# Reordering the next chunk's front inside the tail of a mixer chunk: latents, gelu, keys and the value group of the conv branch

## The chip, the cores and the metric
One Trainium2 chip, 8 cores, the same program on each core with its own sequence of the batch. The metric is the device time of the slowest core in microseconds.

## The reference, cut to what matters
Two layers, each: half a SwiGLU, a hybrid mixer, half a SwiGLU; the width is 1024, the sequence 2048. The change is in the mixer alone:

```python
proj = h @ w_in + b_in                                  # pa | pb | pc | gates
xa  = causal_depthwise_conv(pa[:512], 4 taps)           # branch one
y_a = (rg_lru(xa) * gelu(pa[512:])) @ lru_w_out
cq, ckv, kpe = split(pb)                                # branch two
y_b = attention(rms_norm(cq) @ w_uq, rms_norm(ckv) @ w_ukv, rope(kpe)) @ w_o
c   = pc[:512] * sigmoid(pc[512:])                      # branch three
y_c = silu(layer_norm(causal_depthwise_conv(c, 31 taps))) @ w_pw + b_pw
out = (sig(g0) * y_a + sig(g1) * y_b + sig(g2) * y_c) @ w_out
# rg_lru: a = exp(log_a), u = sqrt(1 - a^2) * (i * x), h_t = a h_(t-1) + u
```

## The kernel before
Activations lie transposed in SBUF, features on partitions, tokens along the free axis. The sequence is cut into four chunks (`tg` 0 to 3) of TC = 512 tokens, and the code calls a chunk `c` and the one after it `n`. Each engine has one program, a list written out by hand in the order in which it runs; engines meet at semaphores only, and every wait in the code names the engine, the operation and its label. An engine runs its list strictly in that order, so an operation whose wait is late holds all that is behind it.

A mixer runs `pe_first` (the front of chunk 0), and then for each chunk `pe_attend` (scores and values) and `pe_tail`. ScalarE and VectorE have the same three parts (`act_first`, `act_attend`, `act_tail`, `dve_first`, ...). The tail of a chunk holds the three output branches: for each of eight output tiles `gate(br, o)` (8 matmuls, sigmoid on ScalarE) and `out(br, o)` (4 matmuls), multiplied and added on VectorE (`add_b`, `add_c`), and then the output projection. Between them lies the front of the next chunk:

- `pe_lat`: latents ckv, cq and the rope part kpe; ScalarE moves them to SBUF and squares them, TensorE sums the squares (`pe_lat_ss`), VectorE transposes the sums, ScalarE takes the root, VectorE the reciprocal, spreads it by a transpose and multiplies (`dve_lat`). `pe_kv` makes keys and values from ckv, `pe_q` the queries from cq. The latents' tiles in SBUF are later those of the recurrence.
- `pe_xa(j)`, j = 0 to 3: two groups, xa (moved by `act_xa_in`, convolved by `dve_xa` with 4 taps) and ga (gelu). The ga group has a fixed PSUM bank, 6 + j % 2, so that pair 2, 3 needs the gelu of pair 0, 1. All other groups go round a ring of six banks (`pe_group`): each waits until the group six before it has been read.
- the recurrence in two pairs: cast to bf16 (`act_cast`), `pe_gates`, two tanhs, two exponentials and a root (`act_gate_pair`), gelu (`act_gelu_pair`), and on VectorE ix, u, scan and m.
- `pe_conv_in(j)`: value and gate of branch three, taken by `act_conv_in` (a copy with bias, and a sigmoid).

The 31-tap convolution of branch three takes 124 operations of VectorE (`dve_taps`) a chunk; `some_taps(n)` draws the next n of them wherever the list has room, and `some_taps(124)` in the tail draws the rest. Behind them follow the layer norm (two sums on TensorE, transposes on VectorE, silu on ScalarE) and branch three's outputs. VectorE makes the normalised input of the next chunk in `steps`, two tiles behind each `add_b` of outputs 0 to 3.

GpSimd issues the weight loads, four buffers deep, in the order of `loads`: a load waits until the load four before it has been used. It also spreads the rope keys (`keys`, L303) and copies the halo of the convolution. `act_table` runs a one-element activation so that a function table is loaded ahead of need.

## Time and profile before

| | us |
|---|---|
| median of 3 runs | 3773.91 (3768.41 to 4170.31) |
| the profiled execution, its time | 3776.83 |
| its span, slowest core | 3775.3 |
| TensorE busy, share of the span | 3299.9, 87% |
| VectorE busy | 1875.5, 50% |
| ScalarE busy | 1367.5, 36% |
| mixer of layer 0, from its first latents to its last output | about 509 to 1414 |
| mixer of layer 1 | about 2363 to 3267 |

All eight cores do the same work; their spans were 3753.8 to 3775.3 us. Times below are of core 1, the slowest. In the rows, PE is TensorE, DVE VectorE, ACT ScalarE and POOL GpSimd. A row of a timeline is: start, duration, engine, line of the code, operation, output and input tiles, count; in brackets the idle time of the engine before it and what ended it.

### The profile page before, as it was taken

Reading aid. Unit: us, or ns where it says so; the run is one execution under the profiler, and the core shown is the slowest. Engines: PE = TensorE matmul, PEld = TensorE weight load, DVE = VectorE, ACT = ScalarE, POOL = GpSimd, SP = SyncE. Lnnn points to the kernel's source line nnn. Section 1 sums busy time; section 2 is a strip of 40 time slices with the busy share of each in tenths; the row PEclk is TensorE's granted clock in tenths of the full one; section 3 lists DMA queues with packets and bytes.
Section 4 is the critical chain, followed back from the end, with each engine's and each line's share of the span. In section 5 each row is a group of like instructions: output and inputs, shape, how many; then the busy total and the mean of one; then the engine's idle time right before and its main releaser. Section 6 shows DMA issues by size and latency. Waiting matters only on the chain.

```text
span 3775.3 us, 45880 instructions; the slowest of 8 cores (3753.8 to 3775.3 us)
## 1 busy us (share of the span) xinstructions
PE 3299.9 (87%) x14920; PEld 1446.1 (38%) x14920; DVE 1875.5 (50%) x2868; ACT 1367.5 (36%) x2123; POOL 416.9 (11%) x693
## 2 busy tenths in 40 slices
PE   6999977588786889999999999675878878999998
PEld 2444433233332334444444444232333333344443
DVE  3222227877786882131211312478888768522213
ACT  2111126455575751111111111554656558311111
POOL 0010010311101010000000001112011110100000
PEclk9999988899898999999999999897989989999998
DMA  7554454576645466444444545553556552744545
GB/s 160 86 89 83 76 96 69 82 133 98 101 93 84 90 98 115 70 76 79 65 81 76 93 78 87 89 84 65 119 96 133 98 90 54 141 78 65 81 72 130
DMA packets 108757, 344.61 MB, mean 91 GB/s; under 512 B 11760, under 2 KB 12016, under 8 KB 106480
## 3 DMA queue, kind: packets, MB, share of 16 engines
q0 software_dynamic: 92736, 286.89, 48.3%
q1 hardware_dynamic: 15792, 54.80, 4.2%
q8 instruction: 128, 2.10, 0.2%
q14 instruction: 101, 0.83, 0.1%
HBM read 602.28 MB, written 26.21 MB: 166 GB/s over the span
## 4 chain that ended last, share of the span: by engine, by line
PE 71%; issue 10%; DVE 9%; ACT 6%; DMA 3%; DVEq 0%; POOL 0%; ACTq 0%; SPq 0%; POOLq 0%
PE ps L470 49%; PE ps L554 16%; DVE acc L1280 3%; PE ps L683 2%; PE ps L664 2%; ACT pt L1032 1%; PE ps L526 1%; DMA wp<-winC 1%; DVE x L1155 1%; ACT pt L795 1%; DMA x<-xT 1%; ACT x L952 1%; ACT x L950 1%; DVE arena L1449 0%; DVE g L1446 0%
## 5 line engine op out<-in xcount | busy, mean ns | idle before, releaser
L470 PE MATMUL ps<-arena,wp 128*128 128x512 bf16 x6080 | 1326.8, 380 | 5.1 <-DVE arena L1155 4.9
L470 PEld LDWEIGHTS ps<-arena,wp 128*128 128x128 bf16 x6080 | 595.2, 98 | 724.4 <-issue 10.2
L1180 DVE TENSOR_TENSOR arena<-g,ps 128x512 bf16<-128x512 f32 x352 | 242.2, 688 | 929.4 <-PE ps L470 907.3
L1280 DVE SCALAR_TENSOR_TENSOR acc<-cb,svecs,acc 128x512 f32<-128x512 f32 x928 | 637.1, 743 | 0.8
L554 PE MATMUL ps<-arena,wp 128*128 128x512 bf16 x2816 | 619.0, 381 | 0.0
L837 ACT ACTIVATE g<-ps 128x512 f32<-128x512 f32 x352 | 210.2, 597 | 973.3 <-PE ps L470 967.5
L470 PE MATMUL ps<-x,wp 128*128 128x512 bf16 (+1 forms) x1536 | 374.2, 389 | 66.2 <-ACT x L964 41.2
L470 PE MATMUL ps<-hm,wp 128*128 128x512 bf16 (+1 forms) x1472 | 360.0, 398 | 63.7 <-ACT x L964 41.2
L554 PEld LDWEIGHTS ps<-arena,wp 128*128 128x128 bf16 x2816 | 276.7, 98 | 336.2 <-issue 8.5
L1192 DVE SCALAR_TENSOR_TENSOR x<-ps,x 128x512 f32<-128x512 f32 x128 | 88.4, 691 | 448.1 <-PE ps L554 448.1
L1032 ACT ACTIVATE pt<-ps 128x1024 bf16<-128x1024 f32 x320 | 261.2, 908 | 9.7 <-PE ps L664 6.7
L470 PEld LDWEIGHTS ps<-x,wp 128*128 128x128 bf16 (+1 forms) x1536 | 151.1, 100 | 265.5 <-issue 103.5
L470 PEld LDWEIGHTS ps<-hm,wp 128*128 128x128 bf16 (+1 forms) x1472 | 147.8, 102 | 259.2 <-issue 107.7
L683 PE MATMUL ps<-pt,arena 128*128 128x512 bf16 (+3 forms) x640 | 176.0, 358 | 75.8 <-ACT pt L1032 72.5
L289 POOL DMA_DIRECT2D wp<-wgb x192 | 101.3, 528 | 1120.1 <-PE ps L470 1118.8
L1050 ACT ACTIVATE g<-ps,svecs 128x512 f32<-128x512 f32 x192 | 130.0, 686 | 228.5 <-PE ps L470 217.6
L795 ACT ACTIVATE pt<-x 128x512 bf16<-128x512 f32 x264 | 148.1, 618 | 176.1 <-PE ps L526 103.8
L470 PE MATMUL ps<-mo,wp 128*128 128x512 bf16 x704 | 179.9, 383 | 24.7 <-DVE cc L1327 21.3
L289 POOL DMA_DIRECT2D wp<-w_a x152 | 80.5, 530 | 873.5 <-PE ps L470 601.7
L289 POOL DMA_DIRECT2D wp<-w_b x152 | 80.2, 528 | 854.8 <-PE ps L470 572.8
L526 PE MATMUL ps<-pt,ones_bf 128*128 128x512 bf16 x224 | 74.6, 412 | 55.4 <-ACT pt L795 51.7
L683 PEld LDWEIGHTS ps<-pt,arena 128*128 128x128 bf16 x640 | 48.5, 99 | 167.9 <-issue 151.9
(134 smaller groups left out, 2424.5 us busy)
## 6 DMA issues: line engine op xcount, KB each, us to landing
wp<-wgb POOLq DMA_DIRECT2D x192, 384.0 KB, 5.9
wp<-w_a POOLq DMA_DIRECT2D x88, 512.0 KB, 5.2
wp<-w_b POOLq DMA_DIRECT2D x88, 512.0 KB, 5.2
wp<-w_a POOLq DMA_DIRECT2D x64, 352.0 KB, 4.5
wp<-w_b POOLq DMA_DIRECT2D x64, 352.0 KB, 4.6
wp<-winA POOLq DMA_DIRECT2D x32, 512.0 KB, 8.1
wp<-winC POOLq DMA_DIRECT2D x32, 512.0 KB, 6.9
wp<-wout POOLq DMA_DIRECT2D x32, 512.0 KB, 7.4
```

Of the source, the lines that this page charges most:

```text
L289: G.e.dma_start(out=dst, in_=src).then_inc(*self.w[n % 4].up(name, 16))
L470: mm = P.e.matmul(ps[0:M, :], lhsT=lhs[k], rhs=rhs[k], start=(k == 0), stop=(k == n - 1))
L526: P.e.matmul(self.psum[b], lhsT=self.ones_bf[:, :], rhs=self.sq[n % 4], start=(k == 0), stop=(k == 7)).then_inc(*s.p_sq.up((nid, tg, k)))
L554: mm = P.e.matmul(self.psum[banks[tc]], lhsT=wv[:, i, :], rhs=self.mid[:, f, tc * TC:(tc + 1) * TC], start=(f == 0), stop=(f == NFC - 1))
L683: mm = P.e.matmul(pO[:, q0:512], lhsT=self.V[:, kb, h // 2, 64 * (h % 2):64 * (h % 2) + 128], rhs=self.pt[t][:, col:col + 512 - q0], start ...
L795: A.e.activation(out=self.sq[n % 4], in_=src, func=AF.Square).then_inc(*s.a_sq.up(label))
L837: A.e.activation(out=self.g[n % 3][:, :], in_=self.psum[self.bank[(F, f, tc, "g")]], func=AF.Silu).then_inc(*s.a_sg.up((F, f, tc)))
L1032: A.e.activation(out=self.pt[n % 3][:, 0:w], in_=self.pair[n % 3][:, 0:w], func=AF.Exp, scale=SCALE).then_inc(*s.a_pt.up((c, h, i)))
L1050: A.e.activation(out=self.g[i % 3][:, :], in_=self.ps((c, "g", br, o)), func=AF.Sigmoid, bias=self.vcol(l, "b_G", br * 8 + o)).then_inc(*s ...
L1180: V.e.tensor_tensor(out=self.mid[:, f, tc * TC:(tc + 1) * TC], in0=self.g[n % 3][:, :], in1=self.psum[self.bank[(F, f, tc, "u")]], op=ALU. ...
L1192: V.e.scalar_tensor_tensor(out=xo, in0=self.psum[self.bank[(F, o, tc)]], scalar=0.5, in1=xo, op0=ALU.mult, op1=ALU.add).then_inc(*s.v_x.up ...
L1280: V.e.scalar_tensor_tensor(out=(self.cc[:, j, :] if tap == 30 else acc[:, 0:TC]), in0=cb[:, tap:tap + TC], scalar=self.vcol(l, "dw_w", 31 ...
```

## The change
- **TensorE.** In a tail, `pe_lat`, the first two `pe_xa` and the sums of squares come behind output 3 of branch two instead of output 5. `pe_kv` moves from ahead of the gates of pair 0, 1 to behind the third and fourth `pe_xa`. `pe_conv_in` is cut in two, and the value group of j = 0 goes ahead of the first three outputs of branch three. In the front of chunk 0 the conv groups of j = 0, 1 go ahead of the gates, and `pe_kv` behind the second pair.
- **ScalarE.** Gelu of a pair goes ahead of its tanhs, and writes a tile of its own (`ge_tile`) instead of the recurrence's, with no wait for u. Both latent roots stand together, the casts ahead of them. Keys and values move behind the tanhs, the exponentials behind those. The conv gate is tanh of half the argument instead of sigmoid. The state copy leaves.
- **VectorE.** `dve_lat_sums` takes both transposes of sums right behind `dve_xa`, the second into the input tile of the recurrence's convolution. `add_b` of outputs 0 to 3 has no tap; 4 to 7 come behind the next chunk's `dve_xa`, each with three taps ahead of it and one inside. `dve_lat` has no taps between its steps. 14 taps stand between ix and u, and the state is copied here ahead of m. The conv product is (1 + t) times half the value.
- **GpSimd and SP.** The loads follow the new order; `keys` comes behind the load of gate 5 instead of gate 7. SP loses the wait for the last state copy.
- v16 shares the tile of r16; cq and ckv have different columns in it.

```diff
-            for part in ("lat", ("A", 0), ("A", 1), "kv", ("A", 2), ("A", 3), ("C", 0), ("C", 1), ("C", 2), ("C", 3), "q"):
+            for part in ("lat", ("A", 0), ("A", 1), ("C", 0), ("C", 1), ("A", 2), ("A", 3), "kv", ("C", 2), ("C", 3), "q"):
...
-                    upto(("gb", c, 1, 7))
+                    upto(("gb", c, 1, 5))
                     keys(nx)
...
 # pe_tail
-        for o in range(6):
+        for o in range(4):
             gate(1, o)
             out(1, o)
         if n is not None:
...
             self.pe_xa(P, n, 0)
             self.pe_xa(P, n, 1)
             self.pe_lat_ss(P, n)
-        for o in range(6, 8):
+        for o in range(4, 8):
             gate(1, o)
             out(1, o)
         if n is not None:
-            self.pe_kv(P, n)
             self.pe_gates(P, n, 0)
             self.pe_gates(P, n, 1)
             self.pe_xa(P, n, 2)
             self.pe_xa(P, n, 3)
+            self.pe_kv(P, n)
...
         for o in range(3):
             gate(2, o)
+        if n is not None:
+            self.pe_conv_v(P, n, 0)
         P.wait_ge(s.a_cs, (c, 3))
         for o in range(3):
             out(2, o)
         for o in range(3, 8):
             if n is not None and o < 7:
-                self.pe_conv_in(P, n, o - 3)
+                if o > 3:
+                    self.pe_conv_v(P, n, o - 3)
+                self.pe_conv_g(P, n, o - 3)
...
 # act_tail
-        for o in range(6, 8):
+        for o in range(4, 8):
             gate(1, o)
+            if n is not None and o == 6:
+                self.act_cast(A, n, 0)
+                self.act_cast(A, n, 1)
         if n is not None:
             self.act_lat_roots(A, n)
-            self.act_kv(A, n)
-            self.act_gate_pair(A, n, (0, 1))
-            self.act_gelu_pair(A, n, (0, 1))
+            self.act_table(A, AF.Gelu_apprx_tanh)
+            self.act_gelu(A, n, (0, 1))
             self.act_xa_in(A, n, 2)
             self.act_xa_in(A, n, 3)
+            self.act_tanh(A, n, (0, 1))
+            self.act_kv(A, n)
+            self.act_exps(A, n, (0, 1))
...
+    def act_pair_1(self, A, c):
+        self.act_table(A, AF.Gelu_apprx_tanh)
+        self.act_gelu(A, c, (2, 3))
+        self.act_tanh(A, c, (2, 3))
+        self.act_exps(A, c, (2, 3))
...
 # act_first, new order behind the latent roots
+        self.act_table(A, AF.Gelu_apprx_tanh)
+        self.act_gelu(A, c, (0, 1))
+        self.act_conv_in(A, c, 0)
+        self.act_cast(A, c, 0)
+        self.act_cast(A, c, 1)
+        self.act_conv_in(A, c, 1)
         self.act_xa_in(A, c, 2)
         self.act_xa_in(A, c, 3)
+        self.act_tanh(A, c, (0, 1))
+        self.act_kv(A, c)
+        self.act_conv_in(A, c, 2)
+        self.act_conv_in(A, c, 3)
+        self.act_exps(A, c, (0, 1))
         self.act_cast(A, c, 2)
         self.act_cast(A, c, 3)
+        self.act_pair_1(A, c)
...
+    def dve_lat_sums(self, V, c):
+
+        s = self
+        V.wait_ge(s.p_sq, ("ckv", c, 1))
+        V.wait_ge(*V.mine)
+        V.e.transpose(out=self.rstd, in_=self.ps(("ss", "ckv", c))).then_inc(*s.v_lat.up(("ckv", c, "tr")))
+        V.wait_ge(s.p_sq, ("cq", c, 2))
+        V.e.transpose(out=self.tin[c[0]][0][:, 0:TC], in_=self.ps(("ss", "cq", c))).then_inc(*s.v_lat.up(("cq", c, "tr")))
...
 # dve_tail
         next(steps)
-        for o in range(6):
-            add_b(o)
-            if o < 4:
-                next(steps)
-                next(steps)
-            else:
-                self.some_taps(2)
+        for o in range(4):
+            add_b(o, 0)
+            next(steps)
+            next(steps)
         if n is not None:
             self.dve_kpe(V, n)
             self.dve_xa(V, n, (0, 1))
+            self.dve_lat_sums(V, n)
         else:
             next(steps)
-        add_b(6)
-        add_b(7)
+        for o in range(4, 8):
+            self.some_taps(3)
+            add_b(o, 1)
         if n is not None:
             self.dve_lat(V, n)
-            self.some_taps(10)
             self.dve_ix(V, n, (0, 1))
-            self.some_taps(6)
+            self.some_taps(14)
             self.dve_u(V, n, (0, 1))
             self.dve_scan(V, n, (0, 1))
-            self.some_taps(4)
             self.dve_m(V, n, (0, 1))
         self.some_taps(124)
```

## Rows read from the trace of the kernel before

**Rows 1.** Busy time by stage: stretch, length, PE, PEld, DVE, ACT, POOL, clock, DMA

```profile
631.00:822.00 191.00, 141.33 (x595) 59.11 (x595) 153.38 (x238) 88.19 (x142) 43.49 (x46) 0.87 0.63 98
865.00:1038.00 173.00, 141.50 (x596) 59.60 (x595) 133.88 (x208) 87.09 (x140) 26.00 (x46) 0.90 0.69 108
1095.00:1268.00 173.00, 138.81 (x591) 58.37 (x590) 118.71 (x184) 85.76 (x138) 26.40 (x47) 0.91 0.68 105
```

**Rows 2.** Timeline of TensorE, tail of chunk 1, layer 0

```profile
900.21 1.89 PE L470 MATMUL ps<-x,wp 128*128 128x512 bf16 x8 [0.45 <-DMA wp<-wgb]
...
906.57 17.65 PE L470 MATMUL ps<-hm,wp 128*128 128x512 bf16 x80 [1.02 <-DVE hm L1155]
...
941.13 3.57 PE L470 MATMUL ps<-q,wp 128*128 128x512 bf16 x8 [10.26 <-DVE q L1317]
...
961.08 8.20 PE L470 MATMUL ps<-hm,wp 128*128 128x512 bf16 x24 [10.30 <-ACT x L964]
...
980.52 4.44 PE L470 MATMUL ps<-cc,wp 128*128 128x512 bf16 x12 [4.05 <-ACT cc L1087]
...
993.19 5.30 PE L470 MATMUL ps<-hm,wp 128*128 128x512 bf16 x16 [2.19 <-DMA wp<-winC]
```

**Rows 3.** Timeline of VectorE, same tail; L1280 is a tap

```profile
893.37 0.69 DVE L1446 TENSOR_TENSOR g<-g,ps 128x512 f32<-128x512 f32 x1 [0.82 <-ACT g L1050]
...
894.64 0.68 DVE L1449 TENSOR_TENSOR arena<-arena,g 128x512 f32<-128x512 f32 x1
...
917.31 0.74 DVE L1295 SCALAR_TENSOR_TENSOR x<-ps,svecs,x 32x512 f32<-32x512 f32 x1 [4.73 <-PE ps L470]
...
931.45 0.69 DVE L1446 TENSOR_TENSOR g<-g,ps 128x512 f32<-128x512 f32 x1
...
947.28 6.71 DVE L1280 SCALAR_TENSOR_TENSOR acc<-cb,svecs,acc 128x512 f32<-128x512 f32 x10
...
966.50 1.41 DVE L1280 SCALAR_TENSOR_TENSOR cc<-cb,svecs,acc 128x512 bf16<-128x512 f32 x2
970.32 0.72 DVE L1481 STREAM_TRANSPOSE acc<-ps 128x512 f32<-128x512 f32 x1 [2.42 <-PE ps L743]
...
982.49 0.75 DVE L1516 SCALAR_TENSOR_TENSOR g<-ps,svecs,g 128x512 f32<-128x512 f32 x1 [3.13 <-PE ps L470]
983.35 0.69 DVE L1519 TENSOR_TENSOR x<-arena,g 128x512 bf16<-128x512 f32 x1
```

**Rows 4.** Timeline of TensorE, tail of chunk 0: the layer norm's first sum and gates

```profile
755.61 1.25 PE L743 MATMUL ps<-cc,ones_bf 128*128 128x512 bf16 x2 [17.78 <-DVE cc L1280]
...
758.36 5.51 PE L470 MATMUL ps<-hm,wp 128*128 128x512 bf16 x24
```

**Rows 5.** Timelines of TensorE and VectorE, tail of chunk 2: latents, first layer-norm transpose

```profile
1136.51 17.65 PE L470 MATMUL ps<-x,wp 128*128 128x512 bf16 x80 [1.62 <-DVE x L1155]
...
1199.64 0.72 DVE L1481 STREAM_TRANSPOSE acc<-ps 128x512 f32<-128x512 f32 x1 [6.45 <-PE ps L743]
```

**Rows 6.** Timeline of ScalarE, tail of chunk 1

```profile
942.24 4.91 ACT L983 ACTIVATE arena<-ps 64x512 bf16<-64x512 f32 x8
947.17 2.07 ACT L986 ACTIVATE arena<-ps 128x512 bf16<-128x512 f32 x4
...
950.55 0.69 ACT L944 ACTIVATE x<-ps,small 128x512 f32<-128x512 f32 x1
...
952.85 0.83 ACT L950 ACTIVATE x<-x,small 128x512 f32<-128x512 f32 x1
...
956.22 1.28 ACT L955 ACT_TABLE_LOAD   x1
957.51 1.33 ACT L955 ACTIVATE x<-x,small 128x512 f32<-128x512 f32 x2
...
1015.05 0.69 ACT L1050 ACTIVATE g<-ps,svecs 128x512 f32<-128x512 f32 x1 [1.38 <-PE ps L470]
```

**Rows 7.** Timeline of VectorE, front of chunk 0: its first queries

```profile
606.07 2.47 DVE L1327 TENSOR_TENSOR cc<-ps,x 128x512 bf16<-128x512 f32 x4
```

More of the change, by code:

```diff
@@ L634, in pe_first @@
         self.pe_lat_ss(P, c)
-        self.pe_kv(P, c)
+        for j in range(2):
+            self.pe_conv_v(P, c, j)
+            self.pe_conv_g(P, c, j)
         self.pe_gates(P, c, 0)
@@ L639, in pe_first @@
         self.pe_xa(P, c, 3)
-        for j in range(4):
-            self.pe_conv_in(P, c, j)
+        self.pe_kv(P, c)
+        for j in range(2, 4):
+            self.pe_conv_v(P, c, j)
+            self.pe_conv_g(P, c, j)
         self.pe_gates(P, c, 2)
@@ L895, in act_xa_in @@
             A.wait_ge(s.v_lru, (c, j - 2, "xa"))
+            A.wait_ge(s.a_rt, ("cq", c))
         elif tg > 0:
@@ L1308, in dve_lat @@
         for what, n, out in (("ckv", 2, self.ckvn), ("cq", 3, self.cqn)):
[L1309 to L1311 removed]
+            V.wait_ge(s.a_rt, (what, c))
+            r = self.r16_at((what, c))
+            V.e.reciprocal(out=self.r16[:, r + 1, :], in_=self.r16[:, r, :]).then_inc(*s.v_lat.up())
+            V.wait_ge(*V.mine)
+            V.e.transpose(out=self.rstd, in_=self.r16[:, r + 1, :].unsqueeze(2).broadcast_to([128, 16, 32])).then_inc(*s.v_lat.up((what, c, "rstd")))
             if tg > 0:
@@ L1338, in dve_first @@
         self.dve_xa(V, c, (2, 3))
-        for j in range(4):
-            self.dve_conv_in(V, c, j)
         self.taps = self.dve_taps(V, c)
@@ L1404, in dve_m @@
         for j in js:
+            V.wait_ge(s.v_lru, (c, j, "scan"))
+            V.e.tensor_copy(out=self.state[:, j:j + 1], in_=self.lru_tile(c, j, 0)[:, TC - 1:TC]).then_inc(*s.v_lru.up((c, j, "state")))
+        for j in js:
             V.wait_ge(s.a_lru, (c, j, "ge"))
-            V.wait_ge(s.a_lru, (c, j, "state"))
-            V.wait_ge(s.v_lru, (c, j, "scan"))
-            V.e.tensor_tensor(out=self.m_a[:, j, :], in0=self.lru_tile(c, j, 1), in1=self.lru_tile(c, j, 0), op=ALU.mult).then_inc(*s.v_lru.up((c, j, "m")))
+            V.wait_ge(s.a_lru, (c, j, "cast"))
+            V.e.tensor_tensor(out=self.m_a[:, j, :], in0=self.ge_tile(c, j), in1=self.lru_tile(c, j, 0), op=ALU.mult).then_inc(*s.v_lru.up((c, j, "m")))
     def some_taps(self, n):
@@ L1440, in dve_tail, with add_b @@
                 self.some_taps(2)
-        def add_b(o):
+        def add_b(o, taps):
             g = self.g[(8 + o) % 3][:, :]
```

109 lines of the change are left out of this document (57 added, 52 removed).

## The prediction, made before the changed kernel had run

> **What bounds the kernel now.** I read the table of stages first, then the lines of each engine in order of time. Only the two mixer stages differ, some 905 us each (509 to 1414 us and 2363 to 3267 us); layer 1 repeats layer 0 to within a few tenths, so every sum below is for layer 0, taken twice. Within a mixer the change touches the first chunk's front (509 to 610 us) and three tails, those of chunks 0, 1 and 2, which carry the next chunk's front. In the tails TensorE is busy for 141 of 191, 141 of 173 and 139 of 173 us [rows 1]; the loss is in a few waits. In chunk 1's tail it stands still for 10.26 us before the keys (it waits for VectorE's normalised latent), for 10.30 us before the third pa pair (its fixed bank waits for gelu), for 4.05 us before branch three's outputs and for 2.19 us on a weight transfer; after each of them the next matmuls run part of the way at half the granted clock [rows 2]. The reader must look at VectorE too: it is busy for 153, 134 and 119 us in the three tails [rows 1], and from 931.45 us to the last tap of the 31-tap convolution at 967.9 us it has no gap [rows 3]. The sums for the layer norm begin right behind that tap. So in chunk 1's tail two chains arrive together, TensorE's (three groups ending at 969.3 us [rows 2]) and VectorE's (967.9 us); in chunk 0's tail VectorE alone sets the end, with TensorE waiting 17.78 us for the tap [rows 4]; in chunk 2's tail the taps are done early and VectorE waits 6.45 us for TensorE's layer-norm sum [rows 5]. The question for the change is what it does to VectorE's chain.
>
> **Where the next latents start.** They move ahead from behind output 5 to behind output 3 of branch two. They need the next chunk's normalised input, of which VectorE makes two tiles per `add_b` of outputs 0 to 3, before and after. TensorE would be there at 899.8 us (gate 4 began at 900.21 after 0.45 of idle time [rows 2]). The loop loses its tap: product to sum was 1.27 us with a tap between, and a dependent pair without one stands 0.86 apart with a product of 0.75, so 0.79 with one of 0.69 [rows 3]. That saves 0.48 us four times, 1.9 us. The latents start at 904.65 instead of 906.57, behind an idle time of 4.9 us instead of 1.02. The clock then costs: 12 matmuls took 4.44 us behind 4.05 us of idle time, against 2.6 at 0.216 each (1.8 more), 24 took 8.20 behind 10.30, against 5.2 (3.0 more) [rows 2]. I take 2 us. So the rope projection ends when it did and VectorE starts on it at 917.3 us as before [rows 3]; TensorE gains nothing.
>
> **What VectorE loses.** Between its last input tile (904.3 us) and 917.3 us it now has nothing queued: 13.0 us of idle time against 4.73. The work that filled this stretch, two `add_b` (2 x 1.95) and eight taps (8 x 0.66, from 6.71 for ten [rows 3]), 9.2 us, moves behind the recurrence's input convolution, which ends at 931.4 us as before. The gap between the rope product and that convolution, in which TensorE still makes the xa groups, stays. From 931.4 us: two transposes into the sums (1.4, and 0.2 of waiting), four times three taps, product, tap, sum (4 x 3.85), so `add_b(7)` ends at 948.6; two reciprocals, two transposes and five norms without a tap in their gaps (5.7), so ckv is ready at 951.3 and cq at 954.3. On TensorE, the ring of six banks ties outputs 6 and 7, the recurrence's gate groups and the third and fourth xa groups to those transposes and products; by that it runs dry several times up to 951 us, all in cover, since what comes next waits too: `act_tanh(0, 1)` must have the normalised cq (its tiles are the latents' own), and the keys' first banks are freed by that tanh.
>
> **ScalarE's chain.** Tanh four times from 954.6 (0.57 each: 956.9), keys and values 4.91 + 2.07, to 963.9, then the exponentials (a table load of 1.28 and 4 x 0.81: 968.4), a load with its dummy (1.5) and the two roots (1.33): 971.2 us [rows 6]. Gelu comes early, at 942 us, and no longer holds the fixed banks: that wait, 10.3 us, goes, as does the one for the keys as a wait of its own. On VectorE the two ix products wait for tanh (2 us), 14 taps end at 967.2, and u waits for the roots until 970.7. Then u, scan, two state copies and m (5.3 us) end at 976.0. The latter copies were ScalarE's; 0.2 each.
> A rule that speaks to this chain: the Trainium skill, ScalarE: Activation LUTs, section What ACT_TABLE_LOAD costs, gives about 2.66 us for a switch, drain included. The trace doesn't show the drain: a load began at 956.22 and the root behind it at 957.51, so a switch is 1.3 us [rows 6]. By the page's figure two switches ahead of u would make each tail an estimated 2.8 us longer, the whole 17 more.
>
> **Sum of the tails.** Chunk 1: 42 taps are left when branch two begins (82 of 124 are done, counted from the code), 30 of them come before u, 12 after m: 8 us more, the last tap at about 983.5 instead of 967.9. The first layer-norm transpose was at 970.3 [rows 3] and will be at 984.3: +14.0. Chunk 0: the same chain for VectorE, with 70 taps left instead of 72: last tap +15.6 - 1.3, +14.3. Chunk 2: no tap is left after ix; the first transpose waits for m at 976.0. Before, it came 63.1 us after the latents (1199.64 less 1136.51 [rows 5]), 969.7 on chunk 1's scale: +6.4. Here the saving on TensorE was real (keys end at 960 us, 9 before) and ScalarE's queue takes it back. Three tails: +34.7.
>
> **The rest.** Moving the conv branch's value group ahead of the outputs fills 1.73 of the 4.05 us of idle time, but the next weights (C1) are released by branch three's own output 1, so TensorE comes to them 1.7 earlier and waits 1.7 longer (2.19 to 3.9 in chunk 1): zero, with a cost of up to 1.85 for a slow clock behind a longer wait (16 matmuls in 5.30 against 3.45 [rows 2]) and a gain of up to 1.2 for faster outputs; I take +0.4. At a tail's end gelu goes ahead of tanh; from the last sigmoid (1015.74 [rows 6]) loads of 1.5, 1.28 and 1.5, two gelus, four tanhs, four exponentials and two roots give the roots at 1028.3, just past VectorE's u at 1027.8: +0.4. Each (1 + t) times value is 0.06 us longer, four a chunk: 0.2. So +1 a tail, 3 a layer. POOL issues weights up to gate 5 only, then the key cast (3.6 us, over at about 924), then gate 6, landing at 930 to 931 where TensorE wants it at 930 to 932: nothing, 1 us if late. SP loses a wait that the m behind it covers: nothing. Sharing small tiles costs nothing; the layer norm saves one table load beside other work.
> First chunk: weights for conv come in place of the keys' and land at about 546 to 551 us, covered partly. Conv in the gelu wait is good, but its two conv inputs, the keys' evictions (7.0) and the fourth gate wait ahead of the exponentials, and the second pair begins behind m(0, 1). Adding up as above gives roots at 606.1, u and scan to 609.3, where the queries began at 606.07 [rows 7]: +3.2, from -3 to +9.
>
> Per layer 34.7 + 3 + 3.2 = 40.9, twice 81.8 us. The profiled execution took 3776.8 us (span 3775.3); the median of the three times is 3773.9, 2.9 lower. 3773.9 + 81.8 = **3855.7 us**, 2.2% slower. A measurement of this kernel tells about 2% (75 us) from no change.
>
> **Rivals.** B, the other side: TensorE's order is what counts, and VectorE's taps find room (fewer idle microseconds than I count, or the roots early). It decides when the last tap and m are done by 960 us instead of 983 and 976. TensorE's chain then ends 9 us earlier per tail: six times, 54 us, 3720. For it: both 10.3 us waits end in things that the change moves. Against it: VectorE's gapless stretch [rows 3] and 17.78 us [rows 4].
> A, half the loss: if the clock doesn't fall behind the 4.9 us wait, everything behind it is 2 us earlier, and if the roots come before the 14 taps end, 3.5 earlier in chunks 0 and 1: 6 x 2 + 4 x 3.5 = 26 less, and the first chunk at its low end 12 less: 3818.
> C, more: the layer norm's sums come after 20 us of stillness in two more tails, and gates, value group and outputs run at half the clock: 32 matmuls, up to 6.9 us a tail, with a missed C1 (1.85) also: 3855 + 6 x 6 = 3892. Against it: behind 17.78 us of waiting 24 matmuls took 5.51 us, almost full speed [rows 4].
>
> **How the numbers follow.** Forecast 0.58 (3825 to 3880 by itself), A 0.14, B 0.15, C 0.13. Slower by over 2% is above 3849.4: six tenths of the forecast and C, 0.48; faster by over 2% (below 3698) needs B with more on top, 0.05; within, 0.47. The range leaves out B and the top of C: 3790 to 3895.
>
> **What would show it.** Right: VectorE idle for some 13 us before the rope product in each tail; the last tap 14 to 16 us later in chunks 0 and 1; the gelu wait of TensorE gone; TensorE waiting over 15 us for the tap in chunk 1's tail, none before; in chunk 2's tail the first transpose behind m. The step most likely to be wrong is the start of the latents: if TensorE doesn't wait there for the input tiles, VectorE's gap is smaller and the sum shrinks by the same.

## The result and the profile after

| | before | after |
|---|---|---|
| time, us (median) | 3772.4 | 3842.7 (lowest 3841.5) |
| ratio | | 1.0189, 95% interval 1.0166 to 1.0212 |
| span of the profiled execution, slowest core, us | 3775.3 | 3840.0 |
| spans of the eight cores, us | 3753.8 to 3775.3 | 3812.5 to 3840.0 |
| TensorE busy, us | 3299.9 | 3305.0 |
| VectorE busy, us | 1875.5 | 1880.6 |

The change costs 1.9%, 70 us, against a forecast of 81.8 us (3855.7 us). Executions in which the cores of one die ran at a lower clock than the others are left out of all comparisons. No engine has more to do; the difference is waiting. A table of marks shows where that waiting lies. Each mark is the start of one VectorE instruction: P the first product of branch two's outputs, R the rope product of the next chunk, S the first transpose of the layer norm's sums, Q the first query. The figures are medians over eight cores and two layers, worked out from the timelines, in us:

| stretch | before | after | difference | forecast |
|---|---|---|---|---|
| front of chunk 0, R to Q | 74.75 | 76.74 | +2.0 | +3.2 |
| P to R, each tail | 23.94 | 23.7 to 24.0 | 0 | 0 |
| tail of chunk 0, R to S | 70.97 | 85.01 | +14.0 | +14.3 |
| tail of chunk 1, R to S | 52.68 | 66.88 | +14.2 | +14.0 |
| tail of chunk 2, R to S | 52.51 | 58.12 | +5.6 | +6.4 |
| tails 0, 1, 2, S to Q | 63.56, 63.25, 63.49 | 63.14, 61.89, 60.89 | -0.4, -1.4, -2.6 | +1 each |

The table of stages of the profile after, the same three tails on its slowest core, core 3 (columns as in [rows 1]). The stretches follow the tails, so they are longer than those of before by what the tails gained. TensorE's busy time moves by 3 us at most, VectorE's by 2 to 4. GpSimd's falls from 43.49 to 26.98 us in chunk 0; that is one copy of the convolution's halo, which comes up again in the last section:

```profile
631.00:836.00 205.00, 138.87 (x592) 58.50 (x592) 151.41 (x235) 85.69 (x138) 26.98 (x46) 0.87 0.57 90
879.00:1066.00 187.00, 140.95 (x600) 59.25 (x599) 136.15 (x212) 84.89 (x137) 27.14 (x46) 0.90 0.63 101
1122.00:1300.00 178.00, 141.60 (x603) 58.85 (x602) 122.94 (x194) 86.26 (x138) 26.53 (x47) 0.92 0.63 104
```

TensorE in chunk 1's tail after the change, core 3 (answers to [rows 2]; this core is 14.7 us later here than the one shown before, by the rope product):

```profile
919.72 19.20 PE L469 MATMUL ps<-hm,wp 128*128 128x512 bf16 x80 [4.93 <-DVE hm L1195]
...
947.10 1.89 PE L469 MATMUL ps<-x,wp 128*128 128x512 bf16 x8 [1.51 <-DVE pt L1347]
...
957.95 0.59 PE L469 MATMUL ps<-mo,gw 128*128 128x512 bf16 x1 [3.24 <-DVE g L1502]
958.33 9.81 PE L469 MATMUL ps<-hm,wp 128*128 128x512 bf16 x32
969.50 2.33 PE L469 MATMUL ps<-q,wp 128*128 128x512 bf16 x8 [1.37 <-ACT x L977]
...
997.47 1.25 PE L750 MATMUL ps<-cc,ones_bf 128*128 128x512 bf16 x2 [21.99 <-DVE cc L1318]
...
1000.22 5.93 PE L469 MATMUL ps<-x,wp 128*128 128x512 bf16 x24
1005.99 1.89 PE L469 MATMUL ps<-hm,wp 128*128 128x512 bf16 x8
1009.65 2.92 PE L469 MATMUL ps<-cc,wp 128*128 128x512 bf16 x12 [1.77 <-ACT cc L1128]
...
1018.20 3.34 PE L469 MATMUL ps<-x,wp 128*128 128x512 bf16 x8 [3.90 <-DMA wp<-wgb]
```

The two waits of 10.3 us of [rows 2], for gelu and for the normalised latent, are gone: the third and fourth xa groups run without a gap at 958.33, and the keys wait 1.37 us. In their place stand one wait of 21.99 us for the last tap and several short ones. From the rope product to the layer norm's sums the waits add up to 31.0 us, against 20.8 before; the rest of the longer stretch is mainly the work of outputs 4 and 5, which now lies behind the rope product. VectorE in the same tail (answers to [rows 3]; L1318 is a tap):

```profile
917.96 1.41 DVE L1195 SCALAR_TENSOR_TENSOR hm<-x,svecs,pt 128x512 bf16<-128x512 f32 x2
932.02 0.74 DVE L1333 SCALAR_TENSOR_TENSOR x<-ps,svecs,x 32x512 f32<-32x512 f32 x1 [12.66 <-PE ps L469]
...
962.23 0.68 DVE L1505 TENSOR_TENSOR arena<-arena,g 128x512 f32<-128x512 f32 x1
...
966.50 2.08 DVE L1367 SCALAR_TENSOR_TENSOR mo<-x,svecs,pt 128x512 bf16<-128x512 f32 x3
...
971.81 9.36 DVE L1318 SCALAR_TENSOR_TENSOR acc<-cb,svecs,acc 128x512 f32<-128x512 f32 x14
984.90 1.31 DVE L1442 TENSOR_TENSOR x<-x 128x512 f32<-128x512 f32 x2 [3.73 <-ACT x L993]
...
989.95 6.71 DVE L1318 SCALAR_TENSOR_TENSOR acc<-cb,svecs,acc 128x512 f32<-128x512 f32 x10
996.58 1.41 DVE L1318 SCALAR_TENSOR_TENSOR cc<-cb,svecs,acc 128x512 bf16<-128x512 f32 x2
998.90 0.72 DVE L1534 STREAM_TRANSPOSE acc<-ps 128x512 f32<-128x512 f32 x1 [0.91 <-PE ps L750]
```

The gap to look at is the first, 12.66 us where 4.73 stood. Behind it VectorE still waits 5.9 us for the recurrence's inputs, as it did before, 1.9 us for the tanhs, and 3.73 us for the roots; otherwise it has no gap up to the last tap. ScalarE there shows why u (L1442) waits: the keys (L1007) and values (L1010) go ahead of the exponentials (L987, L989) and the roots (L993):

```profile
970.97 4.91 ACT L1007 ACTIVATE arena<-ps 64x512 bf16<-64x512 f32 x8
975.90 2.07 ACT L1010 ACTIVATE arena<-ps 128x512 bf16<-128x512 f32 x4
977.98 1.28 ACT L987 ACT_TABLE_LOAD   x1
979.28 0.81 ACT L987 ACTIVATE x<-x,small 128x512 f32<-128x512 f32 x1
...
984.03 1.32 ACT L993 ACTIVATE x<-x,small 128x512 f32<-128x512 f32 x2
```

### The profile page after: what moved, and what is told of

Its sections match the earlier page's. It is cut to its first block, busy times and chain, and to the rows that moved or that the text cites. A ratio compares the mean times of both kernels' runs of the same rounds, so it can differ in the third digit from the quotient of the medians.

```text
span 3840.0 us, 45792 instructions; the slowest of 8 cores (3812.5 to 3840.0 us)
## 1 busy us (share of the span) xinstructions
PE 3305.0 (86%) x14920; PEld 1445.4 (38%) x14920; DVE 1880.6 (49%) x2904; ACT 1347.9 (35%) x2091; POOL 390.6 (10%) x693
## 4 chain that ended last, share of the span: by engine, by line
PE 69%; issue 12%; DVE 10%; ACT 6%; DMA 3%; DVEq 0%; POOL 0%; ACTq 0%; SPq 0%; POOLq 0%
PE ps L469 48%; PE ps L553 16%; DVE acc L1318 3%; PE ps L690 2%; PE ps L671 2%; ACT pt L1066 1%; PE ps L525 1%; DMA wp<-wgb 1%; DVE x L1195 1%; DVE g L1502 1%; DMA wp<-winC 1%; ACT pt L806 1%; DMA x<-xT 1%; DVE cb L1549 0%; ACT x L987 0%
## 5 line engine op out<-in xcount | busy, mean ns | idle before, releaser
L1318 DVE SCALAR_TENSOR_TENSOR acc<-cb,svecs,acc 128x512 f32<-128x512 f32 x928 | 634.5, 743 | 0.8
L750 PE MATMUL ps<-cc,ones_bf 128*128 128x512 bf16 x32 | 11.2, 430 | 128.3 <-DVE cc L1318 125.0
```

The costliest lines, as they stand in the source:

```text
L1318: V.e.scalar_tensor_tensor(out=(self.cc[:, j, :] if tap == 30 else acc[:, 0:TC]), in0=cb[:, tap:tap + TC], scalar=self.vcol(l, "dw_w", 31 ...
```

## The experiments

Two theories for the 14 us. **The first (mine):** it is VectorE's own list. 9.2 us of its work moved from ahead of the rope product, most of it from under the latents' matmuls where VectorE had nothing else to do, to a place where everything waits for it, and ScalarE's order puts the keys' and values' evictions ahead of the roots that u waits for. **The rival:** it is TensorE, with its early latents behind a wait, its slow clock behind waits, and the new order of groups; VectorE's wait is only where that shows. Stretches below are R to S of chunks 0, 1, 2 unless said otherwise, as in the table above. Eleven kernels ran, in three groups; the kernel before ran beside each group, and the last group was on a chip on which it took 3793.5 to 3802.1 us.

### Feeding VectorE in the new gap
The changed kernel, with 12 taps in the gap that the early latents open; outputs 4 to 7 have none ahead of them.

```diff
         for o in range(4):
             add_b(o, 0)
...
+        self.some_taps(12)
         if n is not None:
             self.dve_kpe(V, n)
...
         for o in range(4, 8):
-            self.some_taps(3)
+            self.some_taps(0)
             add_b(o, 1)
```

> The changed kernel, but the twelve taps that stand in threes ahead of outputs 4 to 7 of branch two are drawn before the rope product, in the stretch in which VectorE has nothing queued; the same operations, none more. Theory V (the loss is work that VectorE can't do while it stands still ahead of the rope product): the gap of 12.7 us shrinks to about 4.7, and the stretch from rope product to the layer norm's first transpose becomes 12 x 0.66 = 7.9 us shorter in each of the three tails: chunk 0 from 85.0 to 77, chunk 1 from 66.9 to 59, chunk 2 from 58.1 to 50; six tails, 47 us, about 3795. Rival Q (TensorE's longer standstill at the latents' start and its order set the end): those stretches stay, 3843.

Measured: 3797.5, 3795.2 and 3794.0 us, ratio to before 1.0065 (1.0042 to 1.0088); stretches 77.98, 59.43, 50.49. VectorE on core 6, chunk 1:

```profile
915.02 8.03 DVE L1318 SCALAR_TENSOR_TENSOR acc<-cb,svecs,acc 128x512 f32<-128x512 f32 x12
928.52 0.74 DVE L1333 SCALAR_TENSOR_TENSOR x<-ps,svecs,x 32x512 f32<-32x512 f32 x1 [5.47 <-PE ps L469]
```

Twelve taps, 8.03 us of work, cut the idle time from 12.66 to 5.47 us, and the tails shorten by 7.0, 7.5 and 7.6 us, though not one instruction of TensorE was moved. That is what the first theory said, and nearly its size (7.9).

### The latents back behind output 5
The changed kernel, with TensorE's latents, first two xa and sums of squares, ScalarE's part of them, and the order of weights and rope keys on GpSimd, as before; the rest of the change stays. VectorE has its two `add_b` and their taps under the latents again.

```diff
-                    if o == 3:
+                    if o == 5:
                         for part in ("lat", ("A", 0), ("A", 1)):
...
 # pe_tail, act_tail, dve_tail
-        for o in range(4):
+        for o in range(6):
...
-        for o in range(4, 8):
+        for o in range(6, 8):
...
 # dve_tail, in the loop over outputs 0 to 5
-            add_b(o, 0)
-            next(steps)
-            next(steps)
+            add_b(o, 1)
+            if o < 4:
+                next(steps)
+                next(steps)
+            else:
+                self.some_taps(2)
```

> The changed kernel with the next latents back behind output 5 of branch two, with the taps of outputs 0 to 5 as before the change; gelu first, keys later and the value group ahead stay. Theory V: VectorE's gap is 4.7 us again, the last tap comes about 8 us earlier in chunks 0 and 1 and m about 8 earlier in chunk 2, so rope product to first transpose is near 77, 59 and 50 us: 6 x 8 = 48, about 3795. The other parts then cost chunks 0 and 1 some 6 us each against the kernel before (taps behind a wait for the roots) and give 2 in chunk 2. Rival Q2 (the late keys and the exponentials behind them are the loss, not the latents' place): 3835 or more.

Measured: 3783.3 and 3788.4 us; stretches 76.4, 58.1, 50.2, so 8.6, 8.8 and 7.9 us less. It is about what the taps in the gap gave: both put some 8 us of VectorE's work back in the same place. This edit moves TensorE's work too, so by itself it doesn't tell the two theories apart; the one before does. TensorE in chunk 1, core 2:

```profile
910.54 17.65 PE L469 MATMUL ps<-hm,wp 128*128 128x512 bf16 x80 [1.71 <-DVE hm L1195]
...
978.04 1.25 PE L750 MATMUL ps<-cc,ones_bf 128*128 128x512 bf16 x2 [20.99 <-DVE cc L1318]
```

The wait ahead of the latents is 1.71 instead of 4.93 us (before the change 1.02 and 1.62, [rows 2] and [rows 5]), and the 80 matmuls take 17.65 us again instead of 19.20. The move of the latents alone, with all else as before, was not tried. By the code, gate 6 then needs a PSUM bank that VectorE frees only by a transpose that stands behind output 7 in its old list, and the two lists wait for each other. The early transposes (`dve_lat_sums`) are a part that the move needs.

### The exponentials ahead of the keys

```diff
             self.act_tanh(A, n, (0, 1))
-            self.act_kv(A, n)
             self.act_exps(A, n, (0, 1))
+            self.act_kv(A, n)
```

> The changed kernel, in the tails ScalarE takes the exponentials and roots ahead of the eight key and four value evictions instead of behind them. Theory V: VectorE's wait for the roots ahead of u (3.7 us in chunks 0 and 1) goes, those stretches become 3.7 shorter; in chunk 2, where u waited 11.7 us and nothing else was due, about 3 to 5 shorter, then the evictions and the squares behind them are next. Per layer 10 to 12, 3820. If ScalarE's queue were the whole loss (rival): over 5 in each tail, under 3805. If it doesn't matter: 3843.

Measured: 3818.6, 3818.0, 3817.0 and 3814.3 us, ratio 1.0121 (1.0096 to 1.0145); stretches 81.18, 63.04 and 52.50: 3.8, 3.8 and 5.6 less. u's wait of 3.73 us is what went, as VectorE on core 4 shows, chunk 1:

```profile
968.70 9.36 DVE L1318 SCALAR_TENSOR_TENSOR acc<-cb,svecs,acc 128x512 f32<-128x512 f32 x14
977.97 1.29 DVE L1442 TENSOR_TENSOR x<-x 128x512 f32<-128x512 f32 x2
```

In chunk 2 the rear (S to Q) is 3.1 us longer, 64.02 against 60.89, since the squares for the layer norm now stand behind the evictions on ScalarE, so that 2.5 of the 5.6 stay. VectorE's second transpose there waits 3.20 us for TensorE's sum of those squares, where in the changed kernel it waits for nothing.

### The value group back behind the outputs
The changed kernel with `pe_conv_v(P, n, 0)` no longer ahead of branch three's first outputs.

```diff
-        if n is not None:
-            self.pe_conv_v(P, n, 0)
         P.wait_ge(s.a_cs, (c, 3))
...
-                if o > 3:
-                    self.pe_conv_v(P, n, o - 3)
+                self.pe_conv_v(P, n, o - 3)
```

> The changed kernel with the conv branch's value group of j = 0 behind the first three outputs of branch three again. First transpose to first query is 0.4, 1.4 and 2.6 us shorter in the three tails after the change than before it, where I had forecast 1 longer. If the value group is what did it, these 4.4 us per layer come back: about 3852. If it is the clock and the transfers, or the order at the tail's end, 3843.

Measured: 3845.8 and 3840.0 us, ratio 1.0189 (1.0145 to 1.0233), which doesn't tell it from the changed kernel; the 3852 that was expected did not come. The stages tell the two apart: S to Q 62.88, 64.08 and 63.10 us, so 2.2 us longer in chunks 1 and 2 and the same in chunk 0. TensorE on core 7, the outputs behind the layer norm in chunk 1:

```profile
1007.08 4.05 PE L469 MATMUL ps<-cc,wp 128*128 128x512 bf16 x12 [3.17 <-ACT cc L1125]
```

The wait is 3.17 us and the 12 matmuls behind it take 4.05; with the value group in the wait they are 1.77 and 2.92 (1009.65 above), and before the change they were 4.05 and 4.44 [rows 2]. Over all cores and both layers the median of these 12 matmuls in chunk 1 is 4.42 us before the change, 2.92 after it and 4.83 with the group moved back; in chunk 2 it is 4.29, 2.92 and 5.28. So the group fills the wait, and the outputs run nearer to full speed. Part of this goes again in a longer wait for the next weights, 3.90 us at 1018.20 above. In chunk 0 of the changed kernel the outputs often don't run faster (median 4.03 us; 12 in 4.33 behind 2.27 on core 3), and there the group gains nothing.

### Latents back and keys last, together
The two edits above in one kernel: what is left of the change in the tails is gelu first, the early transposes, latent norms without taps, the taps' new places and the value group.

> The changed kernel with the latents back behind output 5 and, in the tails, the keys' and values' evictions behind the exponentials and roots. Theory V adds the two findings: rope product to first layer-norm transpose 76.4 - 3.8 = 72.6, 58.1 - 3.8 = 54.3 and about 47 us in the three tails (before the change 71.0, 52.7, 52.5), the back ends about 1.5 shorter than before in chunks 0 and 1. Per layer about 4 to 6 us faster than the kernel before: 3760 to 3766. If the two overlap (the roots were waited for only because the latents were late), 3783 stays.

Measured: 3764.9 to 3770.7 us in four runs, ratio 0.9988 (0.9971 to 1.0005); stretches 72.57, 54.29 and 44.61. The whole loss is gone. For chunk 1 the parts add up: 66.88 less 8.75 (latents) less 3.84 (keys) is 54.3, and 54.29 was measured; 1.6 us stay against before. In chunk 2 the same parts lead to 7.9 us below before: the gelu wait of TensorE is gone there, and VectorE has no taps left to make up. Not all of TensorE's saving is free even so. Its values still wait 7.03 us for ScalarE's evictions of the keys, and the layer norm's sum stands behind them.

### Feeding VectorE everywhere
The last kernel, with 7 taps more ahead of the rope product and 8 between it and the recurrence's input convolution; none with outputs 6 and 7.

```diff
+        self.some_taps(7)
         if n is not None:
             self.dve_kpe(V, n)
+            self.some_taps(8)
             self.dve_xa(V, n, (0, 1))
...
         for o in range(6, 8):
-            self.some_taps(3)
-            add_b(o, 1)
+            self.some_taps(0)
+            add_b(o, 0)
```

> As the one before, and VectorE is given taps in its two standing gaps: 7 behind add_b(5), 8 between the rope product and the recurrence's input convolution; none ahead of or inside outputs 6 and 7. Theory V: 10 us of idle time filled, so chunk 0's stretch from rope product to transpose is 72.6 - 10 = 62 to 63 us; in chunks 1 and 2 the latents' norms, and with them tanh and the roots, come 5.3 earlier, about 45 us each; per layer some 25 less than the kernel before, about 3725. Rival (TensorE's work, not VectorE's, is next at once): no more than 5 per tail below the run without these taps, over 3740.

Measured: 3729.4 us in one run, where before had 3765.3 to 3776.7; all eight spans between 3709.3 and 3727.8. Stretches 66.0, 47.4 and 39.9: chunk 2 gained 5 us more than expected, chunks 0 and 1 2 to 4 us less.

### The same taps in the kernel before

```diff
+        self.some_taps(7)
         if n is not None:
             self.dve_kpe(V, n)
+            self.some_taps(8)
             self.dve_xa(V, n, (0, 1))
```

> The kernel before the change with 7 taps behind add_b(5) and 8 between rope product and the input convolution, nothing else. Theory V: VectorE alone set the end in chunk 0's tail, whose stretch drops by 10 from 71.0 to about 61; in chunks 1 and 2 TensorE's gelu wait sets it and nothing changes (52.5). Two layers, 20 us: about 3752. If VectorE was not what set chunk 0's end, 3772.

Measured: 3751.5 to 3763.3 us in six runs, ratio 0.9965 (0.9947 to 0.9982); stretches 64.07, 54.51 and 49.38, against 70.97, 52.68 and 52.51. Chunk 0, where VectorE alone set the end [rows 4], gains 6.9 us. Chunk 1 loses 1.8 and chunk 2 gains 3.1, where nothing had been expected. TensorE on core 5 shows why, first chunk 1, then chunk 2:

```profile
928.90 3.57 PE L470 MATMUL ps<-q,wp 128*128 128x512 bf16 x8 [12.89 <-DVE q L1317]
...
948.85 8.02 PE L470 MATMUL ps<-hm,wp 128*128 128x512 bf16 x24 [10.30 <-ACT x L964]
...
1152.23 3.57 PE L470 MATMUL ps<-q,wp 128*128 128x512 bf16 x8 [7.60 <-DVE q L1317]
```

The keys wait 12.89 us in chunk 1, 2.6 more than before, because VectorE's eight taps behind the rope product, 8.73 us long, hold back the latent's norm; in chunk 2 few taps are left, the norm comes earlier, and the wait is 7.60. The gelu wait of 10.30 us behind it stays in both. So in the old order a faster VectorE gains little past chunk 0, as TensorE then waits for gelu; the new order gains in every tail. The two kernels differ in more than gelu and keys, so which part allows it is argued, not shown.

### The same taps with the latents early
The changed kernel with keys last, 19 taps ahead of the rope product, 8 behind it, none with outputs 4 to 7.

```diff
+        self.some_taps(19)
         if n is not None:
             self.dve_kpe(V, n)
+            self.some_taps(8)
             self.dve_xa(V, n, (0, 1))
...
         for o in range(4, 8):
-            self.some_taps(3)
-            add_b(o, 1)
+            self.some_taps(0)
+            add_b(o, 0)
```

> The changed kernel, latents behind output 3 as in the change, with VectorE's gaps filled: 19 taps ahead of the rope product, 8 behind it, none ahead of or inside outputs 4 to 7, and the evictions behind the roots. Theory V: the place of the latents costs nothing once the gap is fed: chunk 0 near 63 us (85.0 - 12.5 - 5.3 - 3.8), chunks 1 and 2 about 3 above the kernel with the latents back, since four products stand ahead of the norms instead of two: 3735. If the early place costs by itself (a slower clock behind the longer wait, four outputs' work in a row behind it), over 3760.

Measured: 3765.9, 3765.6 and 3761.0 us, ratio 0.9982 (0.9967 to 0.9996); stretches 71.2, 52.65 and 44.9. My expectation of 3735 us missed by 30: with 27 taps drawn by the recurrence's input convolution, against 25 in the kernel with late latents, the early place is still 5 us a tail worse. Two things were open: why both fed kernels came out longer than expected in chunks 0 and 1, and what the early place costs by itself. In the fed kernel with late latents, core 5, chunk 1, VectorE shows

```profile
904.16 8.73 DVE L1318 SCALAR_TENSOR_TENSOR acc<-cb,svecs,acc 128x512 f32<-128x512 f32 x8
912.82 0.99 DVE L1415 TENSOR_SCALAR x<-x,svecs 128x512 f32<-128x512 f32 x2
...
931.02 9.36 DVE L1318 SCALAR_TENSOR_TENSOR acc<-cb,svecs,acc 128x512 f32<-128x512 f32 x14
945.33 0.75 DVE L1318 SCALAR_TENSOR_TENSOR acc<-cb,svecs,acc 128x512 f32<-128x512 f32 x1
946.00 1.41 DVE L1318 SCALAR_TENSOR_TENSOR cc<-cb,svecs,acc 128x512 bf16<-128x512 f32 x2
```

and GpSimd, at the same time,

```profile
904.32 4.05 POOL L303 CAST arena<-x 64x4096 bf16<-64x4096 f32 x1 [2.33 <-DVE x L1340]
```

Fourteen taps take 9.36 us (0.67 each), and eight in a row elsewhere take 5.38; these took 8.73. Seen one by one, a single tap holds the whole loss. This line is of the first two of the eight, the shortest, median and longest in ns:

```profile
L1318 DVE SCALAR_TENSOR_TENSOR acc<-cb,svecs,acc x2: 753/2421/4089, 904.2 to 904.8; 128x512 f32<-128x512 f32 x2
```

The tap that began at 904.83 us, behind the start of the cast, took 4.09 us; the six after it took 0.74 each. The three kernels of the last group ask about that.

### Five taps beside the cast
The fed kernel with late latents and 5 taps where 8 stood.

```diff
             self.dve_kpe(V, n)
-            self.some_taps(8)
+            self.some_taps(5)
```

> The version with the latents back behind output 5 and VectorE fed, with five taps instead of eight between the rope product and the recurrence's input convolution; the other three come later, in the last draw of taps. Theory: GpSimd's cast of the rope keys, which starts with that draw and takes 3.6 to 4.1 us, takes VectorE's time almost one for one, so eight taps took 8.73 us instead of about 5.4 and the convolution began 2.2 us after its input was there. Five taps should then take about 6.7 us and the convolution begin 1.9 us earlier: chunks 1 and 2 about 45.5 and 38 us from rope product to the first layer-norm transpose (were 47.4 and 39.9), chunk 0, where the taps set the end, no change (66.1). Time about 3722 us. Rival, the taps in that place are slow for a reason of their own: five take 5.5 us (8.73 x 5/8), the convolution waits for its input, and the stretches come out the same within 0.3 us of the theory's; then only the length of the draw tells the two apart.

Measured: 3756.2, 3756.2 and 3760.4 us, against 3793.5 to 3802.1 for before. VectorE on core 5, chunk 1:

```profile
909.41 6.74 DVE L1318 SCALAR_TENSOR_TENSOR acc<-cb,svecs,acc 128x512 f32<-128x512 f32 x5
916.08 0.99 DVE L1415 TENSOR_SCALAR x<-x,svecs 128x512 f32<-128x512 f32 x2
...
948.60 2.73 DVE L1318 SCALAR_TENSOR_TENSOR acc<-cb,svecs,acc 128x512 f32<-128x512 f32 x4
951.25 1.41 DVE L1318 SCALAR_TENSOR_TENSOR cc<-cb,svecs,acc 128x512 bf16<-128x512 f32 x2
```

Five taps took 6.74 us, 6.7 had been expected, and 5.5 by the rival: the delay is a fixed 3.4 us, not a slowing of every tap. The time is some 40 us below that of the kernel before on the same chip, as with eight taps on the other chip; the 3722 us that was expected was reckoned from the other chip. But the stretches are the same as with eight: 65.84, 47.28 and 39.89. I had expected 1.9 us off chunks 1 and 2, and that was wrong on both: in chunk 1 the last tap still sets the end, so the three taps come back behind m (4 there instead of 1) and cost what the earlier convolution gave; in chunk 2 a single tap is left at the rope product, and there was nothing to gain.

### Half the cast
Eight taps again, and the rope part of the keys written for four of the eight heads (the other four are left out).

```diff
-                G.e.tensor_copy(out=self.K[64:128, :, c[1] * TC:(c[1] + 1) * TC],
-                                in_=self.tmp(l, 6)[64:128, :].unsqueeze(1).broadcast_to([64, 8, TC])).then_inc(*s.g_kpe.up(c))
+                G.e.tensor_copy(out=self.K[64:128, 0:4, c[1] * TC:(c[1] + 1) * TC],
+                                in_=self.tmp(l, 6)[64:128, :].unsqueeze(1).broadcast_to([64, 4, TC])).then_inc(*s.g_kpe.up(c))
```

> The same version with eight taps, but GpSimd casts the rope part of the keys for four of the eight heads only (the rope part of the other four is left out). Theory: if each microsecond of the cast costs VectorE about one, the cast takes about 2 us instead of 4.05, the eight taps 7.0 us instead of 8.73, and the convolution of the recurrence's input starts 1.7 us earlier in every tail; time some 8 to 10 us below the version with the whole cast. Rival, the cast and the taps have nothing to do with each other: eight taps still take 8.73 us and only GpSimd's row gets shorter.

Measured: one time of 3741.6 us. VectorE, then GpSimd, core 5, chunk 1:

```profile
912.79 7.03 DVE L1318 SCALAR_TENSOR_TENSOR acc<-cb,svecs,acc 128x512 f32<-128x512 f32 x8
```

```profile
912.95 2.34 POOL L303 CAST arena<-x 64x2048 bf16<-64x2048 f32 x1 [2.33 <-DVE x L1340]
```

The cast is 1.71 us shorter and the eight taps are 1.70 us shorter: each microsecond of the cast is one that VectorE stands. The stretches are 64.14, 45.59 and 39.90: 1.9 us less in chunks 0 and 1 than with eight taps and the whole cast, 1.7 less than with five, and nothing in chunk 2, where a single tap is left beside the cast, and it takes 0.75 us. The 8 to 10 us that were expected of the time can't be checked, as the whole cast with eight taps ran on another chip. So "in every tail" of my expectation held for two tails of three.

### Three taps, with the latents early
The fed kernel with early latents, with 3 taps where 8 stood and one ahead of each of outputs 4 to 7.

```diff
             self.dve_kpe(V, n)
-            self.some_taps(8)
+            self.some_taps(3)
...
         for o in range(4, 8):
-            self.some_taps(0)
+            self.some_taps(1)
             add_b(o, 0)
```

> The changed kernel's early latents with VectorE fed and keys last, with three taps instead of eight between rope product and input convolution and one tap ahead of each of outputs 4 to 7. Theory: the cast delayed the input convolution by 2.2 us here too, and TensorE waited 4.06 us at gate 6 for the transpose of the latents' sums behind it; with three taps (2.0 + 3.4 us) the convolution starts as soon as its input is there, that wait falls to about 2 us, and the rope-to-transpose stretch is 50.5 to 51 us in chunk 1 and 43 in chunk 2 (were 52.65 and 44.87); chunk 0 about 71. Rival, the early place costs by itself, because four outputs stand in a row between the convolution and the latents' norms: the stretches stay within half a microsecond, as the four taps ahead of the outputs take back what the earlier start gives.

Measured: one time of 3765.6 us; stretches 67.80, 49.24 and 44.88. TensorE on core 5, chunk 1:

```profile
901.67 19.90 PE L469 MATMUL ps<-hm,wp 128*128 128x512 bf16 x80 [4.93 <-DVE hm L1195]
...
929.75 1.89 PE L469 MATMUL ps<-x,wp 128*128 128x512 bf16 x8 [1.51 <-DVE pt L1347]
```

TensorE's wait at gate 6 is 1.51 us where the same core had 4.39 with eight taps (2 expected), and chunks 0 and 1 gain 3.4 us each, more than either theory gave. Chunk 2 doesn't move (44.88; 43 expected), and that tail has no taps beside the cast, so it shows the early place by itself: 44.9 us against 39.9 with the latents late. Where the 5.0 us come from is seen on ScalarE. It copies the fourth xa, and the tanhs follow right behind; in chunk 2 this copy starts, in this kernel and then in the fed kernel with late latents,

```profile
1165.74 0.69 ACT L918 ACTIVATE x<-ps,svecs 128x512 f32<-128x512 f32 x1 [2.21 <-PE ps L469]
```

```profile
1146.14 0.69 ACT L918 ACTIVATE x<-ps,svecs 128x512 f32<-128x512 f32 x1 [2.21 <-PE ps L469]
```

28.3 us behind the rope product here and 23.3 there: 5.0 us later, while VectorE's norms, with four outputs ahead of them instead of two, end only 4.0 later. With the latents early, TensorE makes two outputs more (24 matmuls, 5.2 us at 0.216 each) between the rope product and that xa, and its latents don't reach the rope product sooner. So where VectorE has no taps left, TensorE's order sets the end, which is the rival's mechanism; in the changed kernel VectorE's list was longer still and hid it. In chunks 0 and 1 of this kernel the early place costs 1.8 us.

## Why the prediction was right, and which terms were off

**The bound.** The forecast rested on VectorE's chain setting the end of the tails. Right: 21.99 us of waiting for the tap in chunk 1 and, in the same place in chunk 0, 40.54 us, where 17.78 stood [rows 4]. TensorE in chunk 0, core 3:

```profile
769.76 1.25 PE L750 MATMUL ps<-cc,ones_bf 128*128 128x512 bf16 x2 [40.54 <-DVE cc L1318]
...
772.51 5.45 PE L469 MATMUL ps<-hm,wp 128*128 128x512 bf16 x24
```

**Start of the latents.** An idle time of 4.9 us was forecast, and the row shows 4.93; the slow clock behind it was taken at 2 us, and 80 matmuls took 19.20 us against 17.65, 1.55 more. P to R is the same within 0.3 us, as forecast: TensorE gains nothing. It was named as the step most likely to be wrong. Rival A, half the loss, wanted no slow clock behind this wait and the roots ahead of the 14 taps' end; the clock fell, u waited 3.73 us for the roots, and A falls.

**VectorE's chain.** Put on the scale of before by the rope product (14.7 us off), core 3 shows, forecast in brackets: gap 12.66 (13.0), output 7 added 948.2 (948.6), cq ready 953.9 (954.3), roots 970.6 (971.2), m done 975.3 (976.0), last tap 983.3 (983.5), first transpose 984.2 (984.3). Each term in front of the last tap is a count times a duration out of [rows 3] and [rows 6], and the steps ahead of the last tap came 0.3 to 0.7 us early. That the last tap is nearer is partly luck: m at 976.0 and 8 us of taps make 984.0, and the forecast wrote 983.5. One description was loose as well. Of the 9.2 us that moved, 6.5 (two `add_b` with their taps and four taps more) stood under the latents; the other four taps stood inside outputs 0 to 3. The sum is the same. The experiments bear out the two causes: filling the gap gives 7.5 us of chunk 1's 14.2, the keys behind the exponentials 3.8, and with the latents moved back and the keys last 1.6 stay, which no run divides further.

**Chunk 2.** The first transpose waits for m, not for a tap, as forecast; VectorE on core 3:

```profile
1227.37 1.30 DVE L1442 TENSOR_TENSOR x<-x 128x512 f32<-128x512 f32 x2 [11.68 <-ACT x L993]
...
1231.82 0.69 DVE L1464 TENSOR_TENSOR mo<-q,x 128x512 bf16<-128x512 f32 x1
1232.42 0.71 DVE L1534 STREAM_TRANSPOSE acc<-ps 128x512 f32<-128x512 f32 x1
```

**The table loads.** Both switches on the way to u show 1.28 us and the next operation right behind (977.98, then 979.28), so the forecast's 1.3 us a switch held. The Trainium skill, ScalarE: Activation LUTs, section What ACT_TABLE_LOAD costs, counts a drain into a switch; this trace doesn't agree with its 2.66 us. No drain is seen, and with one the tails would have come out longer than they did.

**The term that was mis-sized: "The rest", +1 us a tail.** Measured -0.4, -1.4 and -2.6. The value group was put down as zero, on the ground that the next weights take back what it gives, and the clock as +0.4: a cost of up to 1.85 us behind a longer wait for the weights, against a gain of up to 1.2 for faster outputs. With the group moved back, 2.2 us came back in chunks 1 and 2. The next weights do take back part. But the faster outputs are worth more than the bound: the 12 matmuls went from 4.42 to 2.92 us in chunk 1 (1.5), and with the group moved back they are 1.9 us longer in chunk 1 and 2.4 in chunk 2. So the clock behind the wait came out as a gain where the sum took it as a cost. By the stages that is 4.4 of the 7.4 us a layer by which the term was off, though the time of the kernel didn't show it; the other 3 are small costs of the new order that I had added up and that showed, if at all, in chunk 1. Twice 7.4 is 14.8 us, more than the 13.0 between forecast and result.

**The front of chunk 0**: +2.0 instead of +3.2, 2.4 us in all. **Sum:** from chunk 0's rope product to P of chunk 3 the median over cores and layers grew from 828.4 to 860.7 us, 32.3 a layer where 40.9 was forecast, twice 64.7; the spans of the slowest cores differ by 64.7 too, and the median times by 70.3. The changed kernel's cores lie 27 us apart in span, and the last 6 us aren't explained by the stages.

**Rivals.** B, TensorE's order is what counts: m was done at 975.3 us where it needed 960. A saving in the order exists all the same, and comes out once the latents are late, VectorE is fed and the keys go last (47.3 to 47.4 and 39.9 us in chunks 1 and 2, against 52.7 and 52.5 before). C, matmuls at half the clock behind 20 us of stillness: 24 took 5.93 us behind 21.99, not the 10.4 that twice 0.216 each would give.

## What to carry to other kernels

Before moving a step ahead of its neighbours, list what each other engine does in the time that the moved step covered: here 9 us of VectorE work lost its cover, and twelve taps put back into the gap returned 7.0 to 7.6 us a tail, where undoing the move returned 7.9 to 8.8. Then look at the moved engine again once the other is fed: there the early place cost 5.0 us in the tail without taps, by TensorE's own order, and 1.8 us in the other two. On an engine with a strict order, put last what nobody waits for: the keys' evictions cost 3.8 us ahead of the exponentials and nothing behind them in two tails of three. And when a filler goes beside another engine's work, look at its duration there: it may not be free.

The version with gelu first, latents late, keys last and VectorE fed is 1.1% faster than before on two chips (3729.4 us in one run against 3765.3 to 3776.7; with five taps 3756.2 to 3760.4 in three against 3793.5 to 3802.1). For neither was an interval to be had.

## What the runs showed of the hardware

VectorE stands still while GpSimd casts. The cast takes 3.60 us with VectorE idle (in the profiles before and after) and 4.05 beside taps; eight taps take 8.73 us instead of 5.38 beside it, five 6.74 instead of 3.4, and eight 7.03 beside a cast of 2.34. The loss is the cast's length less 0.7 us each time, and one tap has all of it: 4.09 us beside the whole cast, 2.38 beside the half, 0.74 to 0.75 for its neighbours. The Trainium skill, SBUF — State Buffer, section Who interferes with whom, says that a VectorE instruction with two SBUF inputs contends with a GpSimd instruction that reads SBUF, and that their shared port pair is an exclusive lock: whoever issues first has it, and the other waits. The rows agree: a tap reads two SBUF tiles, the first tap began 0.16 us ahead of the cast and took 0.75 us, and the next, at 904.83, ended behind the cast. GpSimd can be the one that waits, too. In the kernel before, in chunk 0's tail, GpSimd's four halo copies began beside a run of 30 taps without a gap:

```profile
738.52 18.69 POOL L330 COPY cb<-cb 128x30 f32<-128x30 f32 x4
```

The first took 17.68 us, until the taps were over, and the other three 0.21 each; after the change two of them beside ten taps took 1.34 us together. Why that one copy waited for all the taps isn't settled here.

TensorE's clock after a wait doesn't follow the wait's length alone: 24 matmuls took 5.93 us behind 21.99 us of waiting and 5.45 behind 40.54 (5.2 at full speed), while 12 took 4.33 behind 2.27 and 2.92 behind 1.77 (2.6 at full speed). What decides between these isn't settled here.
